# Two fused blocks with a mixture of experts: slots ahead of the choice of experts, and the last unit's work in another order

## What was changed

VectorE computes counts, slots and placement right behind the group's choice, and picks the two experts behind them. TensorE forms the counts first, in one product into another bank, and VectorE adds the four tiles' counts. The low part of block 0's first half comes ahead of the full second half. At the end of the loop, the down product of the last unit runs by column halves, each with its own addition and sum of squares; its activations are turned in the middle of the down product before it; its second down slab is cut ahead of its silu and product; and the final scalings of blocks 2 to 4 stand together in the last unit, ahead of `product`.

```diff
--- before.py
+++ after.py
@@ -1433,11 +1433,10 @@
         ones_r = ones[:, :]
         oh = goh[:, :, :].rearrange("p t g -> p (t g)")
         n4 = NGRP
+        pe.matmul(ps[:, 3, 0:4 * n4], ones[:, :], oh, start=True, stop=True).then_inc(sem("prefix_done"), 1)
         pe.matmul(ps[:, 2, 0:4 * n4], below[:, :], oh, start=True, stop=False)
         for d in range(1, 4):
-            pe.matmul(ps[:, 2, d * n4:4 * n4], ones_r, oh[:, 0:(4 - d) * n4], start=False, stop=d == 3)
-        for tt in range(4):
-            m = pe.matmul(ps[:, 2, 4 * n4:5 * n4], ones_r, oh[:, tt * n4:tt * n4 + n4], start=tt == 0, stop=tt == 3)
+            m = pe.matmul(ps[:, 2, d * n4:4 * n4], ones_r, oh[:, 0:(4 - d) * n4], start=False, stop=d == 3)
         m.then_inc(sem("prefix_done"), 1)
 
         def place_first(half, bank):
@@ -1498,6 +1497,21 @@
                 if j == 1 and u >= 1:
                     turn_act(u - 1)
 
+        def last_down():
+
+            u, b = UNITS - 1, BLOCKS - 1
+            pe.wait_ge(sem("aT_ready"), UNITS)
+            pe.wait_ge(ring_lo, len(M_ORDER))
+            for c in range(2):
+                for f in range(2):
+                    slot = M_CUT[(u, 4 + f)] % MS
+                    hi = aTh[:, u % 2, f * P:f * P + P]
+                    lo = aTl[:, u % 2, f * P:f * P + P]
+                    for z, (h, w) in enumerate(((hi, mhi2), (hi, mlo2), (lo, mhi2))):
+                        m = pe.matmul(ps[:, 2 + 2 * (b % 2) + c, :], h, w[:, slot, c * 512:c * 512 + 512],
+                                      start=False, stop=f == 1 and z == 2)
+                m.then_inc(sem("y_half"), 1)
+
         def down2(u):
             b, e = u // EPG, u % EPG
             if e == 0 and b >= 2:
@@ -1513,6 +1527,8 @@
                         m = pe.matmul(ps[:, 2 + 2 * (b % 2) + c, :], h, w[:, slot, c * 512:c * 512 + 512],
                                       start=e == 0 and f == 0 and z == 0, stop=e == EPG - 1 and f == 1 and z == 2)
                 m.then_inc(ring_used, 1)
+                if u == UNITS - 2 and f == 0:
+                    turn_act(UNITS - 1)
 
         place_first(0, 7)
         place_first(1, 6)
@@ -1521,8 +1537,7 @@
             gate_up(u)
             if u:
                 down2(u - 1)
-        turn_act(UNITS - 1)
-        down2(UNITS - 1)
+        last_down()
 
 
     @block.scalar
@@ -2012,11 +2027,12 @@
 
         act.wait_ge(sem("top_ready"), 1)
         act.activation(rt[:, 3, :, 0:4], rt[:, 2, :, 0:4], ACT.Exp).then_inc(sem("top_exp"), 1)
+        act.wait_ge(sem("row_done"), 3 + TX // P)
+        act.dma_start(gfin[:, :], dram["gfin"]).then_inc(sem("tables_in"), 16)
+        cut_up(0, (0, 1))
         act.wait_ge(sem("top_ready"), 2)
         act.activation(rt[:, 9, :, 0:1], rt[:, 8, :, 0:1], ACT.Exp).then_inc(sem("top_exp"), 1)
-        act.wait_ge(sem("row_done"), 3 + TX // P)
-        act.dma_start(gfin[:, :], dram["gfin"]).then_inc(sem("tables_in"), 16)
-        cut_up(0, range(4))
+        cut_up(0, (2, 3))
 
         def block_hi(b, half):
 
@@ -2060,15 +2076,22 @@
             if e >= 2 and b + 1 < BLOCKS:
                 block_hi(b + 1, e - 2)
             cut_up(u + 1, (2, 3))
-            cut_up(u, (4,))
+            cut_up(u, (4, 5) if u == UNITS - 1 else (4,))
             silu(u)
-            cut_up(u, (5,))
+            if u < UNITS - 1:
+                cut_up(u, (5,))
             if e == 1 and b:
                 y_squares(b - 1)
         act_hi(UNITS - 1)
         y_std(BLOCKS - 2, BLOCKS - 1)
-        y_squares(BLOCKS - 1)
-        y_std(BLOCKS - 1, BLOCKS)
+        for c in range(2):
+            act.wait_ge(sem("y_taken"), BLOCKS + c)
+            act.activation(junk[:, c * 512:c * 512 + 512], xs[:, BLOCKS - 1, c * 512:c * 512 + 512], ACT.Square,
+                           accum_out=ss[:, 0, BLOCKS - 1 + c:BLOCKS + c]).then_inc(sem("ss_done"), 1)
+        act.wait_ge(sem("ss_done"), TX // P + BLOCKS + 1)
+        act.wait_ge(sem("y_taken"), BLOCKS + 2)
+        act.activation(ss[:, 1, BLOCKS - 1:BLOCKS], ss[:, 0, BLOCKS:BLOCKS + 1], ACT.Sqrt, bias=ss[:, 1, BLOCKS:BLOCKS + 1],
+                       scale=1.0 / D).then_inc(sem("row_std"), 1)
 
 
     @block.vector
@@ -2699,18 +2722,13 @@
 
         dve.tensor_reduce(r(4, 1, 2), r(6), AX_X, ALU.max)
         dve.drain()
-        one_hot(r(10), r(6), r(4, 1, 2), r(4, 1, 1))
-        dve.scalar_tensor_tensor(r(11), r(10), -1e30, r(6), ALU.mult, ALU.add)
-        dve.drain()
-        dve.tensor_reduce(r(4, 1, 3), r(11), AX_X, ALU.max)
-        dve.drain()
-        one_hot(r(12), r(11), r(4, 1, 3), r(4, 1, 1))
-        dve.tensor_tensor(r(8, 1), r(4, 1, 3), r(4, 1, 2), ALU.subtract).then_inc(sem("top_ready"), 1)
-
         dve.wait_ge(sem("prefix_done"), 1)
         before = ps[:, 2, 0:16].rearrange("p (t g) -> p t g", g=NGRP)
         over = rt[:, 14, :, 0:3]
-        dve.tensor_tensor(over, ps[:, 2, 16:20].unsqueeze(2).to_broadcast([P, NGRP, 3]),
+        total = rt[:, 14, :, 3:4]
+        dve.tensor_reduce(total, ps[:, 3, 0:16].rearrange("p (t g) -> p g t", g=NGRP), AX_X, ALU.add)
+        dve.drain()
+        dve.tensor_tensor(over, total.to_broadcast([P, NGRP, 3]),
                           rc[:, 0:3].unsqueeze(1).to_broadcast([P, NGRP, 3]), ALU.is_gt)
         dve.drain()
         more = lambda q, c: rt[:, 15, q, c:c + NGRP]
@@ -2725,11 +2743,12 @@
                           rt[0:1, 15, 2:3, 4:8].to_broadcast([1, 3, NGRP]), ALU.is_ge)
         dve.drain()
         per_tile = lambda ap: ap.unsqueeze(1).to_broadcast([P, 4, NGRP])
+        dve.wait_ge(sem("prefix_done"), 2)
         dve.scalar_tensor_tensor(r(11), before, float(P), per_tile(more(3, 0)), ALU.is_ge, ALU.mult)
-        dve.tensor_tensor(r(6), before, per_tile(rc[:, 4:8]), ALU.add)
+        dve.tensor_tensor(r(12), before, per_tile(rc[:, 4:8]), ALU.add)
         dve.tensor_reduce(rt[0:1, 8, 0:3, 8:9], rt[0:1, 8, 0:3, 4:8], AX_X, ALU.add)
         dve.drain()
-        dve.tensor_tensor(r(11), r(11), r(6), ALU.add)
+        dve.tensor_tensor(r(11), r(11), r(12), ALU.add)
         dve.tensor_scalar(rt[0:1, 8, 0:3, 9:10], rt[0:1, 8, 0:3, 8:9], float(NGRP - 1), None, ALU.min)
         dve.drain()
         dve.tensor_tensor(r(11), r(11), r(5), ALU.mult)
@@ -2743,6 +2762,13 @@
             m = dve.tensor_scalar(place1[:, tt, :], iota[:, :], rt[:, 8, tt, 10:11], None, ALU.is_equal)
         m.then_inc(sem("routed"), 1)
 
+        one_hot(r(10), r(6), r(4, 1, 2), r(4, 1, 1))
+        dve.scalar_tensor_tensor(r(11), r(10), -1e30, r(6), ALU.mult, ALU.add)
+        dve.drain()
+        dve.tensor_reduce(r(4, 1, 3), r(11), AX_X, ALU.max)
+        dve.drain()
+        one_hot(r(12), r(11), r(4, 1, 3), r(4, 1, 1))
+        dve.tensor_tensor(r(8, 1), r(4, 1, 3), r(4, 1, 2), ALU.subtract).then_inc(sem("top_ready"), 1)
         dve.wait_ge(sem("top_exp"), 1)
         dve.tensor_reduce(r(4, 1, 4), r(3), AX_X, ALU.add)
         dve.wait_ge(sem("top_exp"), 2)
@@ -2817,11 +2843,10 @@
 
         lo2(0, range(4))
         block_full(0, 0, 7)
+        block_low(0, 0)
         block_full(0, 1, 6)
         dve.wait_ge(sem("hT_done"), 3)
         dve.tensor_copy(meta0[:, :], ps[:, 4, 0:ROW - D])
-        dve.drain()
-        block_low(0, 0)
         block_low(0, 1)
         LATE = EPG * (BLOCKS - 1)
         for u in range(UNITS):
@@ -2837,19 +2862,37 @@
             if e == 1 and b:
                 y_add(b - 1)
             lo2(u, (4,))
+            if u == UNITS - 1:
+                lo2(u, (5,))
+                for late in range(2, BLOCKS - 2):
+                    y_final(late)
             product(u)
-            lo2(u, (5,))
+            if u < UNITS - 1:
+                lo2(u, (5,))
             if u == LATE:
                 dve.wait_ge(sem("tables_in"), 32)
                 y_inverse(0, BLOCKS - 2, 1)
                 y_final(0)
-            if u > LATE:
-                y_final(u - LATE)
+            if u == LATE + 2:
+                y_final(1)
         act_low(UNITS - 1)
-        y_final(EPG)
+        b = BLOCKS - 1
+        dve.wait_ge(*block_landed(b))
+        dve.tensor_copy(tok_i[:, b:b + 1], xs[:, b, M_TOK:M_TOK + 1])
+
+        def y_half(c):
+            half = slice(c * 512, c * 512 + 512)
+            dve.wait_ge(sem("y_half"), c + 1)
+            dve.tensor_tensor(xs[:, b, half], xs[:, b, half], ps[:, 2 + 2 * (b % 2) + c, :], ALU.add)\
+               .then_inc(sem("y_taken"), 1)
+
+        y_half(0)
         y_inverse(BLOCKS - 2, BLOCKS - 1, 2)
         y_final(BLOCKS - 2)
-        y_add(BLOCKS - 1)
+        y_half(1)
+        dve.wait_ge(sem("ss_done"), TX // P + BLOCKS)
+        dve.tensor_scalar(ss[:, 1, BLOCKS:BLOCKS + 1], ss[:, 0, BLOCKS - 1:BLOCKS], 1.0 / D, EPS, ALU.mult, ALU.add)\
+           .then_inc(sem("y_taken"), 1)
         y_inverse(BLOCKS - 1, BLOCKS, 3)
         y_final(BLOCKS - 1)
```

## The computation

```python
# 512 tokens, D 1024, 4 groups of 4 experts, expert width 256
g_logits = xf @ w_group + b_group
g_weight, g_idx = lax.top_k(jax.nn.softmax(g_logits, axis=-1), 1)
e_logits = (xf @ w_router + b_router).reshape(n_tok, N_GROUPS, EXPERTS_PER_GROUP)
e_in_group = jnp.take_along_axis(e_logits, g_idx[:, :, None], axis=1)[:, 0]
e_val, e_idx = lax.top_k(e_in_group, TOP_K_EXPERT)           # two experts of the group
e_weight = jax.nn.softmax(e_val, axis=-1) * g_weight
...
act = jax.nn.silu(gate) * up * combine[:, :, None]
out = jnp.einsum('nef,efd->nd', act, w_down)
...
return rms_norm(h + out, norm_final_g)
```

## The kernel as it stood

| what | value |
|---|---|
| median of 3 runs | 2317.45 us |
| profiled execution, its own time | 2316.0 us |
| its span | 2314.2 us |
| TensorE busy over the span | 2173.4 us (94%) |
| VectorE busy over the span | 1444.1 us (62%) |
| ScalarE busy over the span | 1019.6 us (44%) |
| granted clock, mean | 0.966 |
| moved by DMA over the span | 285.74 MB, mean 123 GB/s |

### Its profile

How to read it: one execution, slowest core, us unless ns; L and a number is a source line. 1 busy time by engine, 2 the same in 40 slices (tenths; PEclk the granted TensorE clock), 3 DMA queues, 4 the chain that set the end, 5 groups by cost and what they waited for, 6 DMA issues and landing times.

```text
span 2314.2 us, 30782 instructions
## 1 busy us (share of the span) xinstructions
PE 2173.4 (94%) x11724; PEld 1737.4 (75%) x11724; DVE 1444.1 (62%) x2661; ACT 1019.6 (44%) x1544; POOL 622.0 (27%) x293
## 2 busy tenths in 40 slices
PE   4999999899999999989999989999989998989997
PEld 2777658688888888866667768888867866778886
DVE  3575854389864798766676455415443258379998
ACT  3433752352321333225357254324333257358886
POOL 1231002322232223332410334444443424210001
PEclk8999999799999999988999989999989999999999
DMA  7421112223333233322320113233222323359996
GB/s 265 155 95 61 37 65 91 78 66 117 118 104 125 92 110 123 109 92 77 126 75 1 55 55 100 92 100 97 94 82 83 99 76 74 122 220 410 369 365 263
DMA packets 81758, 285.74 MB, mean 123 GB/s; under 512 B 10665, under 2 KB 13130, under 8 KB 80780
## 3 DMA queue, kind: packets, MB, share of 16 engines
q1 hardware_dynamic: 74768, 259.26, 32.7%
q0 software_dynamic: 3168, 13.68, 1.5%
q10 hardware_dynamic: 3676, 10.84, 1.4%
HBM read 277.96 MB, written 9.48 MB: 124 GB/s over the span
## 4 chain that ended last, share of the span: by engine, by line
PE 75%; DVE 13%; ACT 4%; POOL 2%; issue 2%; DVEq 2%; DMA 2%; SPq 1%; ACTq 0%; POOLq 0%
PE ps L743 32%; PE ps L812 13%; PE ps L1495 5%; DVE ps L2472 4%; PE ps L788 3%; PE ps L1513 3%; PE ps L1105 2%; PE ps L1121 2%; PE ps L1358 2%; PE ps L1054 2%; POOL x L668 1%; PE ps L1162 1%; DVE mlo L2770 1%; PE ps L879 1%; PE ps L871 1%
## 5 line engine op out<-in xcount | busy, mean ns | idle before, releaser
L662 POOL TENSOR_TENSOR wlo<-wraw,whi 128x1024 fp32r<-128x1024 f32 x208 | 505.6, 2433 | 1089.6 <-ACT whi L1536 1089.4
L743 PE MATMUL ps<-hhi,whi 128*128 128x512 f32 x1616 | 586.6, 363 | 6.4 <-POOL wlo L662 5.2
L743 PE MATMUL ps<-hlo,whi 128*128 128x512 f32 x1616 | 580.1, 359 | 0.0
L743 PE MATMUL ps<-hhi,wlo 128*128 128x512 f32 x1616 | 577.2, 357 | 0.0
L1536 ACT ACTIVATE whi<-wraw 128x1024 fp32r<-128x1024 f32 x208 | 219.5, 1056 | 414.0 <-DMA wraw<-in_w_all 162.6
L743 PEld LDWEIGHTS ps<-hhi,whi 128*128 128x128 f32 x1616 | 304.5, 188 | 76.4 <-issue 26.7
L743 PEld LDWEIGHTS ps<-hhi,wlo 128*128 128x128 f32 x1616 | 303.6, 188 | 47.1
L743 PEld LDWEIGHTS ps<-hlo,whi 128*128 128x128 f32 x1616 | 304.5, 188 | 45.1 <-issue 1.0
L2472 DVE CUSTOM_DVE_ANT_0 ps<-wraw,crow,mod 128x256 f32<-128x256 f32 x384 | 240.0, 686 | 13.7 <-issue 4.6
L2770 DVE TENSOR_TENSOR mlo<-mraw,mhi 128x1024 fp32r<-128x1024 f32 x168 | 198.6, 1220 | 6.1 <-ACT mhi L2006 5.1
L812 PE MATMUL ps<-alo,whi 128*128 128x512 f32 (+1 forms) x528 | 188.0, 356 | 0.0
(11 more groups left out here) (375 smaller groups left out, 3491.4 us busy)
## 6 DMA issues: line engine op xcount, KB each, us to landing
wraw<-in_w_all SPq DMA_DIRECT2D x288, 512.0 KB, 3.6
mraw<-in_w_moe SPq DMA_DIRECT2D x168, 512.0 KB, 6.0
mraw_b<-in_w_mod SPq DMA_DIRECT2D x10, 512.0 KB, 15.4
slot_rows<-in_slot_rows ACTq DMA_DIRECT2D x1, 3612.0 KB, 17.8
xs<-slot_rows POOLq DMA_DIRECT2D x7, 516.0 KB, 7.0
mraw_a<-in_w_mod SPq DMA_DIRECT2D x6, 512.0 KB, 10.8
x<-in_xT SPq DMA_DIRECT2D x1, 2048.0 KB, 9.8
fl<-in_four ACTq DMA_DIRECT2D x2, 1024.0 KB, 5.6
```

The source lines that it names most:

```text
L662: pool.tensor_tensor(wlo[:, slot, :], wraw[:, AT_W[n] % RING, :], whi[:, slot, :].bitcast(F32), ALU.subtract).then_inc(lo_split, 1)
L743: m = pe.matmul(ps[:, bank + b, 0:w], a, r[:, c0:c0 + w], start=k == 0 and q == 0, stop=k == KT - 1 and q == 2)
```

## Measured

About level: a run takes 0.16% more time than it did.

The changed kernel takes 2321.39 us (median of 22 runs, 2315.63 to 2326.29) against 2318.34 us before (22 runs, 2311.76 to 2322.00). The ratio is 1.0016, 95% interval 1.0008 to 1.0023: slower by 0.16%, about 3.7 us with 1.9 to 5.3 us as its interval (the medians differ by 3.05 us), a small loss but clear of noise.

What follows compares the result with a forecast made beforehand. The prediction took the experts' stage to be bound by TensorE, with DMA and VectorE close behind. Its terms: 2317.45 - 1.4 (front) - 1.5 (late units) + 1.9 (last unit) = 2316.45, say 2316.4 us, range 2311 to 2321.

Steps and rivals of the forecast that it cites:

- The last unit: End of the loop: a second low part and three scalings delay the last down product 2.4 us; net 1.9 us lost.
- The tail: After the last down product: halving the last addition and square saves about 0.5 us, no more.
- The front: Start of the experts' stage: placement some 2.4 us earlier, but weights arrive as before; 1.4 us of 2.8 gained.
- The late units: Between 2256 and 2290 us TensorE loses 1.48 us; moving three final scalings away gives about 1.5 us.
- The way to slower that the forecast named: Weights' supply takes back the front gain, late units' idle time returns, last unit's loss stays: 2319.4 us; chance of slower 0.02.

## Afterwards

### Why the prediction was wrong

The forecast was a slight gain, 2316.4 us from 2317.45, in a range of 2311 to 2321. The kernel became slower, 2321.39 against 2318.34 us, ratio 1.0016 (1.0008 to 1.0023). The main cause is the last unit (the last of the 28 steps, one expert of one block each): three final scalings that VectorE does there ahead of the last `product`, for which TensorE waits. With these scalings alone put back, the kernel took 2318.23 us, 0.9996 of before (0.9987 to 1.0005), and from the turn of unit 26's activations to the end of the last down product, called the last unit here, 9.2 us instead of 15.2. A turn is a transpose on TensorE, and times "from the logits' turn" count from the last transpose of the router's logits, with which the changed stage begins.

- **The last unit, forecast 1.9 us lost with the tail: this step failed, by its size.** It saw the second low part and three scalings ahead of the last product, and put the delay of the last down product at 2.4 us. That part was right: behind unit 26's turn the last `product` came 4.1 us later, where 4.4 were forecast, and with 17 products that nobody reads in the wait, so that TensorE did not idle, the last unit took 12.76 us against 10.45 before, 2.3 us more. The step had priced the products behind the wait at their old rate. In the changed kernel TensorE idles 3.7 us, its granted clock falls from 1.00 to 0.52, and the next twelve matmuls take 2.56 + 2.46 us, where they took 1.40 + 1.39 behind the filler; with the turn ahead of them that is another 2.5 us (15.25 - 12.76). The tail, from the last down product to the issue of the last output, gained 4.66 - 4.30 = 0.36 us, against 0.5 forecast. Together 4.4 us lost in the profiled execution instead of 1.9.
- **The front, forecast 1.4 us gained: this step failed too.** Placement did start 2.3 us earlier and the first gate product 2.6. The forecast counted only 1.4 us of that, by when VectorE is free for low parts, and so far it held: TensorE waited 1.0 us for VectorE and began unit 0's down product 1.2 us earlier (31.11 us after the logits' turn, before 32.33). Two things that it did not price took everything: block 1's rows, which TensorE used to reach in the very moment in which they landed (34.91 and 35.06 us after that turn), landed 1.6 to 1.9 us later where block 1's turn kept its place, and TensorE waited 2.2 to 2.5 us for them. Had they landed as before, the gain left at this place would have been some 0.3 us (an estimate from 35.06 - 34.91 and the 0.2 us by which TensorE starts ahead of the next fetch). And with that wait removed by a later turn of block 1, waits of 1.14 and 0.47 us came back in units 3 and 6 and unit 7 stood at 91.3 us, before 91.1; their chain goes through a slab of weights that lands in 9.27 us, at 409 to 410 GB/s, and through VectorE. At unit 25 the changed front was 0.2 to 0.5 us behind the kernel before in three of four traces. In the fourth, the profiled execution of the changed kernel, it was 2.8 us behind, where the clock stood at 0.50 for 3.4 us behind the wait.
- **The late units, forecast 1.5 us gained: right, with a somewhat smaller gain.** TensorE's idle time in the stretch fell from 1.48 to 0.32 us. From unit 25 to unit 26 it takes 8.74 us instead of 9.88, 1.1 us, and with the scalings put back 9.89.
- **The sum.** With the front's usual 0.4 us: 0.4 - 1.1 + 4.8 - 0.4 = 3.7 us, which is the measured 0.16% of 2318 us; with an interval of 1.9 to 5.3 us the agreement to a tenth is luck. Between the forecast of 1.0 us gained and these 3.7 us lost lie 2.5 us of the lower clock in the last unit, 1.8 us at the front and 0.4 us in the late units. (The last unit's 4.8 us were 3.8 in one run and 5.1 in another with the same wait, as the clock came back sooner or later.) The way to slower that the forecast named, that the supply takes back the front's gain and the late units' idle time returns, came true in its first half only, and there the rows of block 1 took the gain first; the rest was lost by the clock, which it did not name. With the front put back alone the kernel still took 2320.56 us, 1.0009 of before (1.0000 to 1.0018), and the wait of 3.7 us stayed, so the front is not the main cause. That interval overlaps with the changed kernel's; the front's share, 0.3 to 0.6 us, is from the traces at unit 25.
- **The chances.** 0.95 for a change of less than 0.5% was borne out; the direction was not.

What stays open: why the rows of block 1 land 1.6 to 1.9 us later. Their scatter starts 0.6 us later, as it waits for the experts' weights, whose choice was moved behind slots and placement; the rest lies in how long the scatter and the fetch take, and no run shows why. Whether unit 7 is held by the weights' supply or by VectorE's work was not parted either. How often an execution falls to the lower clock at the front is not known, as only the profiled ones show it: one of the three that had the wait for block 1.

### What to carry to other kernels

Work that nobody waits for should be placed by what is behind it in program order: three scalings moved to where the engine "has time" stood ahead of the one result that TensorE needed, and that cost 6.1 us in the last unit. Whether they would be free behind that result was not tried. A wait of the matmul engine near the end of a kernel is to be priced with what comes behind it: here 3.7 us of idling made the next 2.8 us of products take 5.0. And an earlier start is worth only what the arrivals behind it leave: here the rows of block 1, and some units later a slab of weights, each came no sooner for the earlier start. Look for the first piece of the chain that is a DMA and count from there.

### What the runs showed of the hardware

- After waits of 3.7 us TensorE's granted clock was at the lower level in all three traces that had one (0.52, 0.50 and 0.50 over the products behind it), and it did not come back at once: behind the six products at the lower clock, which took 2.56 us in each, the first six of the last down product took 2.46 us in the changed kernel, 1.50 us with the front put back, and 2.57 us with block 1 turned later.
- After waits of 2.2 and 2.3 us ahead of block 1's turn it stayed at 1.00; after one of 2.5 us, at the same place in the program, it stood at 0.50 for 3.4 us. Up to there the instructions of these three traces are the same, but not the clock: over the placement products, 12 to 15 us after the logits' turn, it was 1.00 in the two and 0.88 in the third.
- At the front all six traces show the lower level already, 0.50 from 6 to 9 us after the logits' turn, where TensorE was busy for 0 to 1.87 of the 3 us; it came back during the placement products.
- Seventeen products whose result nobody reads, 3.85 us of them, made the last unit 2.5 us shorter than idling did, in the traces.
